# Paged decode attention: value pages loaded by GpSimd's queue, key pages by SyncE's

### Which function is being tuned?

```python
def sb_block(q, k, v, bias, q_pos, k_pos):
    z = jnp.einsum('bqhd,bkhd->bhqk', q.astype(F32), k.astype(F32)) * (DH_A ** -0.5)
    z = z + bias.astype(F32)[None, :, None, None]
    mask = k_pos[None, :] < q_pos[:, None]
    lneg = jnp.where(mask, jax.nn.log_sigmoid(-z), 0.0)
    tail = lax.cumsum(lneg, axis=3, reverse=True) - lneg
    a = jnp.where(mask, jnp.exp(jax.nn.log_sigmoid(z) + tail), 0.0)
    return jnp.einsum('bhqk,bkhd->bqhd', a, v.astype(F32))
# sampled sequences: k and v are the pages of cache_sb_k, cache_sb_v that
# page_table (8 x 8, int32) names, followed by the 4 new keys and values
```

### What does the change do?

All value pages but those of sequence 0 are asked for by GpSimd, after its memset; SyncE keeps the key pages, with the same waits, and they follow one another with no value page between. GpSimd asks for sequences 1 to 3 at once, and then for group 1 two pages per sequence at a time, behind the same `o_full` waits as before. The semaphores per value buffer become one for sequence 0, one for the rest of group 0 and one for group 1.

```diff
         @block.sync
         def _(sp):
-            cache_k, cache_v = (d[n].rearrange("l n p h c -> (l n) p (h c)") for n in ("cache_sb_k", "cache_sb_v"))
-            load_pages(sp, table, cache_v, 1, 0, PAGES, vp[1], v_in[1])
+            cache_k = d["cache_sb_k"].rearrange("l n p h c -> (l n) p (h c)")
             for u, (b, f) in enumerate(units[KS:], KS):
                 sp.wait_ge(z_full, u - KS + 1)
                 load_pages(sp, table, cache_k, b, HALF * f, HALF, kp[:, u % KS], k_in[u % KS])
-                if u in (KS + 1, KS + 3):
-                    bb = 2 + (u - KS) // 3
-                    load_pages(sp, table, cache_v, bb, 0, PAGES, vp[bb], v_in[bb])
-            for j in range(0, PAGES, 2):
-                sp.wait_ge(o_full, j + 2)
-                for bb in range(BG):
-                    load_pages(sp, table, cache_v, BG + bb, j, 2, vp[bb][:, j:j + 2], v_in[bb])
             sp.wait_ge(z_full, 2 * B)
...
         @block.gpsimd
         def _(pool):
             pool.memset(qB[:, :, :, :], 0.0).then_inc(q_zero, 1)
+            cache_v = d["cache_sb_v"].rearrange("l n p h c -> (l n) p (h c)")
+            for bb in range(1, BG):
+                load_pages(pool, table, cache_v, bb, 0, PAGES, vp[bb], v_first)
+            for j in range(0, PAGES, 2):
+                pool.wait_ge(o_full, j + 2)
+                for bb in range(BG):
+                    load_pages(pool, table, cache_v, BG + bb, j, 2, vp[bb][:, j:j + 2], v_last)
...
-                for bb in range(BG):
-                    pe.wait_ge(v_in[bb], 16 * PAGES * (g + 1))
+                if g == 0:
+                    pe.wait_ge(v_in, 16 * PAGES)
+                    pe.wait_ge(v_first, 16 * PAGES * (BG - 1))
+                else:
+                    pe.wait_ge(v_last, 16 * PAGES * BG)
```

More of the change, by code:

```diff
@@ L846, in decode_attention @@
         ps = s.ps("ps", [P, 8, BANK])
-        q_zero, q_set, bias_set = (s.sem(n) for n in ("q_zero", "q_set", "bias_set"))
+        q_zero, q_set, bias_set, v_first, v_last = (s.sem(n) for n in ("q_zero", "q_set", "bias_set", "v_first", "v_last"))
         kt_even, kt_odd = s.sem("kt_even"), s.sem("kt_odd")
@@ L2629, in program @@
         we_in, x0_in, k_in = ([s.sem(f"{n}{j}") for j in range(r)] for n, r in (("we_in", WR), ("x0_in", XS), ("k_in", KS)))
-        v_in = [s.sem(f"v_in{j}") for j in range(B // 2)]
+        v_in = s.sem("v_in")
         wo_in = [s.sem(f"wo_a_in{j}") for j in range(KD // 2)]
@@ L2666, in program @@
                             even_input(nc, d, const, vcol, prefT, xe, xl, mixT, qT, kT, v, kt, qS, kS, last_rows, pool_bufs, w, we_in, kt_out, v_out)
-                        attention_steps(nc, d, const, half, biasB, biasN, biasR, biasR_in, mixT, qT, kT, v, kt_out, v_out, table, kp, k_in, vp0, v_in[0])
+                        attention_steps(nc, d, const, half, biasB, biasN, biasR, biasR_in, mixT, qT, kT, v, kt_out, v_out, table, kp, k_in, vp0, v_in)
                     with ExitStack() as ctx2:
```

### What did one profiled run look like?

One profiled execution on the slowest core, in us unless ns is written; L12 is line 12 of the kernel. 1 busy time (PEld: TensorE's weight loads), 2 busy tenths in 40 slices (PEclk: granted clock), 3 DMA queues, 4 the chain that ended last, 5 costly groups with the idle time before them and its releaser, 6 DMA issues. The chain is left out here.

```text
span 2271.1 us, 28108 instructions
## 1 busy us (share of the span) xinstructions
PE 2021.5 (89%) x11281; PEld 1619.0 (71%) x11281; DVE 1102.9 (49%) x1799; ACT 658.3 (29%) x1167; POOL 94.6 (4%) x149
## 2 busy tenths in 40 slices
PE   5999988877566989999999799899999999948998
PEld 5999986555332439999999585595586577637885
DVE  5331114887230224543444457755856856765351
ACT  4211113776220113322222322331232232242221
POOL 0000000000000000000000001101100110110000
PEclk9999998999788999999999898997999999979999
DMA  4111114000767204776594325524543534664651
GB/s 150 41 40 56 57 29 147 6 1 7 230 182 223 69 33 80 124 138 150 117 205 138 133 91 182 183 87 158 192 157 116 209 125 139 245 227 135 188 156 33
DMA packets 177128, 282.66 MB, mean 124 GB/s; under 512 B 15236, under 2 KB 110280, under 8 KB 175883
## 3 DMA queue, kind: packets, MB, share of 16 engines
q1 hardware_dynamic: 152597, 191.51, 30.3%
q0 software_dynamic: 24256, 88.82, 10.7%
q10 hardware_dynamic: 144, 0.52, 0.1%
HBM read 185.70 MB, written 95.31 MB: 124 GB/s over the span
## 5 line engine op out<-in xcount | busy, mean ns | idle before, releaser
L1392 PE MATMUL pre_ps<-x_xh,pre_wh 128*128 128x358 f32 (+1 forms) x792 | 261.0, 330 | 6.7 <-DVE pre_wl L1514 6.7
L1393 PE MATMUL pre_ps<-norm_xl,pre_wh 128*128 128x358 f32 (+1 forms) x792 | 259.8, 328 | 0.0
L1394 PE MATMUL pre_ps<-x_xh,pre_wl 128*128 128x358 f32 (+1 forms) x792 | 259.4, 328 | 0.0
L426 PE MATMUL proj_ps<-x_xe,proj_wh 128*128 128x368 f32 x480 | 161.1, 336 | 4.8 <-DVE proj_wl L539 4.8
L428 PE MATMUL proj_ps<-x_xe,proj_wl 128*128 128x368 f32 x480 | 159.5, 332 | 0.0
L427 PE MATMUL proj_ps<-lo_xl,proj_wh 128*128 128x368 f32 x480 | 159.2, 332 | 0.0
L1392 PEld LDWEIGHTS pre_ps<-x_xh,pre_wh 128*128 128x128 f32 x792 | 150.4, 190 | 8.1 <-DVE pre_wl L1514 7.2
L1393 PEld LDWEIGHTS pre_ps<-norm_xl,pre_wh 128*128 128x128 f32 x792 | 150.3, 190 | 0.0
L1394 PEld LDWEIGHTS pre_ps<-x_xh,pre_wl 128*128 128x128 f32 x792 | 150.3, 190 | 0.0
L1820 PE MATMUL head_ps<-head_cl,head_wh 128*128 128x358 f32 (+1 forms) x384 | 125.2, 326 | 0.0
L1819 PE MATMUL head_ps<-head_ch,head_wh 128*128 128x358 f32 (+1 forms) x384 | 125.0, 325 | 0.0
(11 more groups left out here) (404 smaller groups left out, 4088.8 us busy)
## 6 DMA issues: line engine op xcount, KB each, us to landing
head_Cs<-in_state_C POOLq DMA_DIRECT2D x32, 1024.0 KB, 5.8
out_C_s<-head_Cs POOLq DMA_DIRECT2D x32, 1024.0 KB, 4.7
x_xnT<-in_cache_sb_k SPq DMA_DIRECT2D x64, 256.0 KB, 2.9
all_w<-in_w_in_c SPq DMA_DIRECT2D x32, 512.0 KB, 9.4
all_w<-in_w_in_a SPq DMA_DIRECT2D x24, 512.0 KB, 3.9
paged_vp<-in_cache_sb_v SPq DMA_DIRECT2D x48, 256.0 KB, 2.9
x_dram<-low_low SPq DMA_DIRECT2D x16, 536.0 KB, 9.3
ca_dram<-low_low SPq DMA_DIRECT2D x16, 536.0 KB, 10.0
```

The lines of the kernel that those rows point to most:

```text
L426: pe.matmul(out, wh[:, t % 2, k, :], xh[:, k, c0:c1], start=(k == 0), stop=False)
L1392: pe.matmul(out, wh[:, t % 2, k, :], xh[:, k, c0:c1], start=(k == 0), stop=False)
L1393: pe.matmul(out, wh[:, t % 2, k, :], xl[:, k, c0:c1], start=False, stop=False)
L1394: last = pe.matmul(out, wl[:, t % 2, k, :], xh[:, k, c0:c1], start=False, stop=(k == KD - 1))
```

### How fast was the old version?

| what | value |
|---|---|
| median of 3 runs | 2274.99 us (2272.51 to 2287.51) |
| profiled execution, its own time | 2272.9 us |
| its span | 2271.1 us |
| decode stage in the span (first to last matmul) | 564.3 to 708.9 us |
| next stage's first matmul | 711.2 us |
| DMA share and rate, 580 to 600 us | 0.78, 229 GB/s |
| DMA share and rate, 680 to 700 us | 0.82, 250 GB/s |
| PE busy, 680 to 700 us | 1.77 of 20 us |
| a page load, issue to landing, median | 2.9 us |
| GpSimd's DMA issue, of 512 KB (median) | 0.53 us |
| GpSimd's DMA issue, of 1 MB | 0.75 to 0.77 us |

### What was predicted before the run?

The prediction took SyncE's single row of page requests, about 1.1 us a page, to bound the decode stage. The last output would start near 664 instead of 698.23 us, saving 34: 2275 - 34 = 2241 us, range 2228 to 2262.

### Faster or slower?

Run time went down by 1.1%.

| | before | after |
|---|---|---|
| median | 2275.86 us (4 runs, 2272.51 to 2287.51) | 2252.51 us (4 runs, 2250.15 to 2253.30) |
| ratio | | 0.9894, 95% interval 0.9869 to 0.9919 |
| profiled execution, its span | 2272.9, 2271.1 us | 2253.3, 2251.7 us |
| GpSimd's memset at the head of the decode stage | 564.2 us | 565.0 us |
| first output starts | 643.2 us | 631.8 us |

The kernel is 23.4 us faster by the medians. From the stage's memset to the next stage's first matmul it was 147.0 us and is 123.4: 23.6 us less. (The two profiled spans differ by only 19.4 us: this execution's decode stage began 0.8 us later, and the later stages, whose work is unchanged, took 3.4 us longer in it. The other three executions of the changed kernel were up to 3.2 us shorter in span.)

A forecast was written before the change was run, and what follows sets the result against it.

The forecast's parts named there:

- the forecast's main statement: Decode stage: SyncE's single row of page requests, about 1.1 us a page, sets the rate more than the DMA engines.
- over 1%: Whole kernel: the outcome class faster by over 1%, given a chance of 0.78.
- The second half: Group 1's 32 value pages on GpSimd run from 622 to about 660 us; last output near 664 instead of 698.23.
- The first half: 24 value pages (27 us) leave the keys' row; first output starts near 620 us instead of 643.
- the forecast's own 0.9 us a page: Decode stage, both streams at once: at most 290 GB/s, 0.9 us a page; 24 value and 24 key pages by about 609 us.
- The other side: GpSimd's requests cost 3 us a page or more: last 32 pages end at 741, 43 us later, about 2318 us; slower 0.08.

### Why was the prediction right about the cause and too high on the gain?

**The cause.** The kernel became 23.4 us faster (2275.9 to 2252.5 us) because the decode stage was held up by one engine's row of requests, and the change split that row in two. SyncE asked for every cache page, about 1.1 us apiece, although a page landed 2.9 us after its request and the DMA engines moved only some 230 GB/s. That was the forecast's main statement, and it holds. With a second requester the engines reached 390 GB/s. With SyncE alone asking for all pages in another order, so that its 7 us of waiting near the end were filled with value pages, the stage gained 6.5 us of the change's 23.6; and 104 requests at 1.1 us each without any gap would, by estimate, still end some 6 us behind the changed kernel. The Trainium skill, page "DMA: Bandwidth & Descriptors", section "Issuing engines are not separate DMA queues", says that starting DMAs from several engines saves only the time to initiate them, "which is usually small relative to the DMA itself". By that rule the gain here is saved issue time, and the trace agrees; but in this kernel the issue was the larger part: 1.1 us a page, where 256 KB at the measured 390 GB/s take 0.67 us.

**How near it came.** The forecast was 34 us, the gain 23.4 us. The time lies in the stated range of 2228 to 2262 us because that range was wide enough for the miss below. The change is 1.06% faster, with an interval of 0.81 to 1.31%, so whether it is "over 1%" stays open.

**Two halves, one behind the other.** With only the 24 value pages of the first group moved to GpSimd, the first output came 11.2 us earlier (67.8 us into the stage instead of 79.0) and nothing else changed; with only the 32 pages of the second group moved, the last output followed the first 10.9 us sooner (44.1 instead of 55.0 us). The stage gained 10.7 and 10.9 us, together 21.6 of the 23.6, with a scatter of up to 2 us in such a piece between traces of the same requests.

**The second half was sized right.** The forecast had the last output 44 us behind the first: GpSimd at 1.2 us a page. Measured were 43.6 us: 1.15 us a page over 32 pages, some 4 us from the output's start to the first request and 3 us to land. When SyncE took half of these pages behind its keys, the 5.6 us wait for the last of them was gone and the last output followed the first another 4.1 us sooner: after the change GpSimd's pace is what ends last, not the bandwidth.

**The first half was sized wrong, and this is the step that failed.** The forecast put the first output at 620 us, 23 us earlier; it came at 631.8, 11.4 us earlier, and the total came out at 23 instead of 34 us. What it left out is TensorE's and VectorE's own work between the keys and the first output. It let the first 24 key pages land by 609 us and the output start 11 us later. The last of these pages was asked for at 608.59 us and landed 3.0 us later, at 611.6; the output came 20 us after that. From the moment TensorE turns the keys of unit 8, no key page holds it up any more in either kernel, and yet the first output is 25.6 us away in the old one (617.61 to 643.19) and 23.8 in the changed one (607.96 to 631.76): units still to be turned and scored, a wait of 5.9 or 5.8 us while VectorE makes the weights, and the turning of the weights, part of it at the lower clock:

```profile
617.61 3.48 PE L884 MATMUL dec_ps<-all_const,x_xnT 128*128 128x128 f32 x16 [9.46 <-DMA x_xnT<-in_cache_sb_k]
...
629.17 1.97 PE L884 MATMUL dec_ps<-all_const,x_xnT 128*128 128x128 f32 x8 [5.92 <-DVE dec_kT L1018]
```

By the forecast's own 0.9 us a page the keys of unit 8 (44 pages of both kinds from 565 us on) are there at 605 us; with the 25.6 us of the old trace behind them the first output would have been put at about 630.

Two readings beside it were wrong as well.

- It took all 24 value pages, 27 us, as a load on the keys. The first eight of them were free: SyncE asked for them from 565.1 to 573.3 us, and its first keys had to wait until 575.0 anyway, for unit 0 to be scored and its buffer to come free. (The old trace had the sign: 1.7 us between these two blocks, and 0.8 between the others.) With just these eight moved to GpSimd the stage did not get shorter (147.7 against 147.0 us), and in the changed kernel SyncE's first request is at 576.2. Only 16 pages, about 18 us, were a load, and TensorE's waits for keys, 21.0 us, were about the most to be had from earlier keys.
- It capped the engines at 290 GB/s; they reached 390. That its landing time of 609 us came out near the measured 611.6 is luck: the keys started 11 us later than it had them, the engines were faster, and between its requests SyncE waited for units to be scored.

**The collision of the streams held up the keys, and how much of the miss is due to it stays open.** Ahead of the first output 7.2 us of waits for keys stayed, because with the DMA share at 1.04 the pages of the first three units took up to 5.8, 8.0 and 10.3 us to land instead of 2.9. With the value pages of sequences 2 and 3 held back, those pages landed in 2.9 to 3.6 us and the first output came 2.7 us sooner (64.1 us into the stage instead of 66.8), little more than the scatter; but then the held-back pages met later keys (391 GB/s from 605 to 615 us), and SyncE's 4.4 us for four pages, against TensorE's 3.5, left 7.4 us of waits. Had the keys landed in 2.9 us throughout, the first output would, by an estimate from the rows, start at 624 to 626 us, 6 to 8 us sooner; no run shows this. The Trainium skill, page "DMA: Bandwidth & Descriptors", section "Where 436 GB/s comes from", gives 435 GB/s as the ceiling of the paths into SBUF, and says that for transfers between HBM and SBUF a limit of about 358 GB/s binds. The 390 GB/s measured over 10 us, all of it pages on their way from HBM, agrees with the first and lies above the second; the measurement decides.

**The other side.** The slower ending needed GpSimd to take 3 us a page or more; it took 1.15, through the whole stage, with 0.54 us for the issue itself, as its 512 KB stores had shown before (0.53 us).

### What carries over to other kernels?

When an engine's requests follow each other at a fixed pace while each lands at its plain latency, the row of requests is the limit, and a second requesting engine helps up to the engines' rate; the pace of each requester, with its register load, is then the number to sum. Before counting what leaves such a row, look for the waits in it: requests that filled a wait are worth nothing when they go (eight pages, 9 us of requests, gained nothing here). And a stream that comes earlier gives back at most the waits for it, 21.0 us here, after which the consumer's own work up to the next mark has to be summed from its rows.

### What did the runs show of the hardware that I had not expected?

- Two requesters together, SyncE and GpSimd, had the DMA share at 1.04 and 390 GB/s with 2 KB rows; I had taken 290 for the most.
- Waits that stay the same in sum can cost differently. From 575 to 605 us, 3.2, 0.8 and 3.2 us of waiting went with a granted clock of 0.96, 0.70 and 0.66 (10 us windows), so in part at 1.2 GHz, and scores of a unit took up to 1.94 us instead of 1.07; with more and shorter waits, while the values were held back, it was 1.00, 1.00 and 0.99.
- GpSimd's requests kept their 1.15 us (two of the first 24 took 1.2 and 1.5) while VectorE copied keys beside them and the engines were full.
- A page's time to land grew with the DMA share: 2.9 us at 0.7 to 0.8, up to 10.3 us at 1.04.
